# Retention scores of two heads at once, on the two row halves of the TensorE array, with the steps run over pair, key block and head

### What does this kernel compute?

```python
def hybrid_layer(x, norm_g, w_in, ..., layer):              # called for 2 layers
    proj = rms_norm(x, norm_g) @ w_in
    a = diff_attention(aq, ak, av, lam, subln_g, lam_init) * silu(az)
    c = short_conv(cx, cb, cc, conv_w) * silu(cz)
    r = retention(rq, rk, rv) * silu(rz)
    g = sigmoid(gates).reshape(b, s, 3, 1024)
    merged = sum(g[:, :, i] * (branch[i] @ w_branch[i]) for i in range(3))   # a, c, r
    return x + merged @ w_out

def retention(q, k, v):      # for each head h, written without chunks:
    # q, k rotated; out[t] = sum over s <= t of decay_h ** (t - s) * (q[t] . k[s]) / 8 * v[s]
    return rms_norm(out)     # over the 128 features of a head
```

### What was edited?

The 16 steps of a layer run over pair of heads, key block and head (`retention_step`) instead of head and key block. In an even step the score matmuls of both heads of the pair are given out together, in turns on rows 0 to 63 and 64 to 127 of the array, into banks 6 and 7; an odd step has none. With the new order heads 0 and 1 are summed after steps 7 and 8, heads 2 and 3 after 15 and 16. So the squares of head 2 move on ScalarE from step 14 to behind `gate(0, 1)`, just before those of head 3; `mean_square(2)` moves from step 15 to the end of round 0 of the merge, where `mean_square(3)` was, and that to behind the first tile of round 1.

```diff
+        def retention_step(i):
+            return 2 * (i // 8) + i % 2, i % 8 // 2
...
                 def out_squares(h):
-                    act.wait_ge(r_o_done, 16 * l + 4 * h + 4)
+                    act.wait_ge(r_o_done, 16 * l + 8 * (h // 2) + 7 + h % 2)
                     if h > 0:
                         act.wait_ge(rst_done, 4 * l + h)
...
-                    w = (NC - i % NC) * P
+                    w = (NC - retention_step(i)[1]) * P
...
-                    if 12 <= i < 15:
+                    if 12 <= i < 14:
                         out_squares(i - 12)
                 out_root(0)
                 out_root(1)
                 gate(0, 0)
                 gate(0, 1)
+                out_squares(2)
                 out_squares(3)
                 out_root(2)
                 out_root(3)
...
-                    h, w = i // NC, (NC - i % NC) * P
+                    h, j = retention_step(i)
+                    w = (NC - j) * P
...
-                    dve.wait_ge(r_s_done, n + 1)
+                    dve.wait_ge(r_s_done, 8 * l + i // 2 + 1)
...
                 for i in range(16):
                     n = 16 * l + i
-                    h, j = i // NC, i % NC
-                    qh, ql, kh, kl = turned_pair(4 + h // 2)
-                    rows = slice(HD * (h % 2), HD * (h % 2) + HD)
                     conv_free(i + 2)
                     if 8 <= i < 12:
                         branch_turn(i - 8)
-                    if i >= 2:
-                        pe.wait_ge(r_a_done, n - 1)
-                    three(bank[6 + n % 2][:, 0:(NC - j) * P], (kh[rows, cols(j)], kl[rows, cols(j)]),
-                          (qh[rows, j * P:SEQ], ql[rows, j * P:SEQ]), True, True).then_inc(r_s_done, 1)
+                    if i % 2 == 0:
+                        h, j = retention_step(i)
+                        qh, ql, kh, kl = turned_pair(4 + h // 2)
+                        if i >= 2:
+                            pe.wait_ge(r_a_done, n)
+                        for part, (a, b) in enumerate(((kh, qh), (kh, ql), (kl, qh))):
+                            for e in range(2):
+                                rows = slice(HD * e, HD * e + HD)
+                                ins = pe.matmul(bank[6 + e][:, 0:(NC - j) * P], a[rows, cols(j)], b[rows, j * P:SEQ],
+                                                start=part == 0, stop=part == 2)
+                        ins.then_inc(r_s_done, 1)
                     if i >= 1:
                         retained(i - 1)
                     if 8 <= i < 12:
                         pe.wait_ge(btl_done, 8 * l + i - 8 + 1)
-                    if i >= 13:
+                    if 13 <= i < 15:
                         mean_square(i - 13)
                     feature_tile(conv + 2 + i, bank[4 + i % 2][:, :])
                 retained(15)
...
                         feature_tile(s + jh, bank[b4 + jh][:, :])
+                        if nn == 1 and jh == 0:
+                            mean_square(3)
...
                     if nn == 0:
-                        mean_square(3)
+                        mean_square(2)
```

### What did one profiled run look like?

One profiled execution on the slowest core, in us unless ns is written; L12 is line 12 of the kernel. 1 busy time (PEld: TensorE's weight loads), 2 busy tenths in 40 slices (PEclk: granted clock), 3 DMA queues, 4 the chain that ended last, 5 costly groups with the idle time before them and its releaser, 6 DMA issues.

```text
span 2121.6 us, 24510 instructions
## 1 busy us (share of the span) xinstructions
PE 2086.3 (98%) x9944; PEld 1708.4 (81%) x9944; DVE 765.1 (36%) x1269; ACT 805.4 (38%) x1416; POOL 916.3 (43%) x468
## 2 busy tenths in 40 slices
PE   7999999999998999999999999999999999999998
PEld 6888888877788888888888877888888887788886
DVE  3111100777833111100456563711133566462112
ACT  4222222467753222213444533422233544352222
POOL 3444444246752444444344332544425443264441
PEclk9999999999999999999999999999999999999999
DMA  5333223221033333322322222323232222223231
GB/s 169 99 99 97 92 99 110 78 73 37 31 101 99 99 92 97 99 96 93 125 82 75 72 70 72 106 90 99 95 127 83 78 70 70 80 90 99 90 100 70
DMA packets 244112, 191.26 MB, mean 90 GB/s; under 512 B 6432, under 2 KB 208800, under 8 KB 243616
## 3 DMA queue, kind: packets, MB, share of 16 engines
q1 hardware_dynamic: 244000, 189.70, 28.8%
HBM read 187.58 MB, written 2.10 MB: 89 GB/s over the span
## 4 chain that ended last, share of the span: by engine, by line
PE 95%; DVE 2%; ACT 2%; issue 0%; DMA 0%; POOL 0%; SPq 0%; DVEq 0%; ACTq 0%
PE bank L1556 30%; PE bank L1557 29%; PE bank L1558 29%; PE bank L1550 3%; PE bank L1758 1%; PE bank L1924 1%; PE bank L1778 1%; PE bank L1785 1%; DVE x_tok L1096 0%; DVE xn L1093 0%; ACT junk L725 0%; DMA x_tok<-in_x 0%; ACT x_hi L705 0%; DVE xn L1114 0%; DVE xt_lo L1122 0%
## 5 line engine op out<-in xcount | busy, mean ns | idle before, releaser
L617 POOL TENSOR_TENSOR w_lo<-w_raw,w_hi 128x1024 fp32r<-128x1024 f32 x326 | 790.2, 2434 | 905.6 <-ACT w_hi L705 904.6
L1556 PE MATMUL bank<-xt_hi,w_hi 128*128 128x512 f32 (+1 forms) x1504 | 582.9, 388 | 12.0 <-DVE xt_lo L1122 10.8
L1557 PE MATMUL bank<-xt_lo,w_hi 128*128 128x512 f32 (+1 forms) x1504 | 578.0, 384 | 0.0
L1558 PE MATMUL bank<-xt_hi,w_lo 128*128 128x512 f32 (+1 forms) x1504 | 577.8, 384 | 0.0
L705 ACT ACTIVATE w_hi<-w_raw 128x1024 fp32r<-128x1024 f32 x326 | 341.6, 1053 | 247.2 <-DMA w_raw<-in_ffn_w_down 144.3
L1556 PEld LDWEIGHTS bank<-xt_hi,w_hi 128*128 128x128 f32 x1504 | 285.4, 190 | 75.9 <-DVE xt_lo L1122 12.0
L1558 PEld LDWEIGHTS bank<-xt_hi,w_lo 128*128 128x128 f32 x1504 | 285.2, 190 | 55.8
L1557 PEld LDWEIGHTS bank<-xt_lo,w_hi 128*128 128x128 f32 x1504 | 285.6, 190 | 53.6
L1556 PE MATMUL bank<-w_hi,xt_hi 128*128 128x512 f32 (+1 forms) x456 | 178.1, 391 | 0.0
L1151 DVE TENSOR_TENSOR h_raw<-bank,act_gate 128x512 f32<-128x512 f32 x44 | 30.4, 692 | 400.1 <-PE bank L1558 400.1
L1558 PE MATMUL bank<-w_hi,xt_lo 128*128 128x512 f32 (+1 forms) x456 | 174.6, 383 | 0.0
(11 more groups left out here) (289 smaller groups left out, 2895.3 us busy)
## 6 DMA issues: line engine op xcount, KB each, us to landing
w_raw<-in_w_in SPq DMA_DIRECT2D x132, 512.0 KB, 3.7
w_raw<-in_ffn_w_down SPq DMA_DIRECT2D x44, 512.0 KB, 3.5
w_raw<-in_ffn_w_gate SPq DMA_DIRECT2D x43, 512.0 KB, 3.7
w_raw<-in_ffn_w_up SPq DMA_DIRECT2D x43, 512.0 KB, 3.7
w_raw<-in_w_out SPq DMA_DIRECT2D x24, 512.0 KB, 3.5
w_raw<-in_w_branch SPq DMA_DIRECT2D x24, 512.0 KB, 3.3
w_raw<-in_w_qkv SPq DMA_DIRECT2D x16, 512.0 KB, 3.7
x_tok<-in_x SPq DMA_DIRECT2D x4, 512.0 KB, 7.0
```

Of the source, the lines that this page charges most:

```text
L617: pool.tensor_tensor(lo_slots[i], raw_slots[i], f32(hi_slots[i]), ALU.subtract).then_inc(lo_ready, 1)
L1556: pe.matmul(out_ap, ah, bh, start=first, stop=False)
L1557: pe.matmul(out_ap, ah, bl, start=False, stop=False)
L1558: return pe.matmul(out_ap, al, bh, start=False, stop=last)
```

### How fast was the old version?

| | |
|---|---|
| time, median of 3 | 2124.95 us (2124.72 to 2125.17) |
| profiled execution: time, span | 2123.4 us, 2121.6 us |
| granted TensorE clock, mean | 0.997 |
| PE busy | 2086.3 us (98%) |
| ACT, DVE, POOL busy | 805.4 us (38%), 765.1 us (36%), 916.3 us (43%) |
| chain that ended last | PE 95%, DVE 2%, ACT 2% |
| DMA, mean | 90 GB/s |

### Did it help?

Run time went up by 0.9%.

The changed kernel takes 2143.89 us (median of 4, 2143.54 to 2144.88) against 2124.84 us for the kernel before: ratio 1.009, 95% interval 1.0073 to 1.0108. It is 19 us slower. The forecast was slower, 2136.8 us with a range to 2140; the side was right, the size 7 us short. The profiled execution spans 2141.8 us.

What follows compares the result with a forecast made beforehand. TensorE was taken to bound the stage, busy for 98% of the span with 95% of the chain of waits. 2125 - 11 (scores) + 23 (late slabs) = 2137 us; predicted 2136.8 us, range 2132 to 2140, slower 0.89.

Steps and rivals of the forecast that it cites:

- The scores: Retention stage: a pair costs one trio, 0.73 us; six trios gone, 4.4 us, with row-half changes 5.6 us a layer gained.
- The two trios that give nothing: Retention stage, steps 9 and 11: the tile waits for `ba_lo` anyway, so two of eight vanished trios a layer gain nothing.
- The four waits: Merge rounds 0 and 1 wait 5.9 and 5.7 us for slabs merge+2 and merge+3: 11.6 us a layer, 23 in all.
- The other side: Merge: GpSimd has both slabs ready in time, the gain stands alone, 2114 us; chance of faster 0.07.

### Why the forecast had the side right and the size wrong

The main cause of the slowdown is the place that the change gave to the squares of heads 2 and 3. In GpSimd's program the low part of slab merge+2, which TensorE needs for round 0 of the merge behind the stage, stands behind the low part of head 2's squares, and that of merge+3, with which round 1 starts, behind head 3's. With head 2's squares put behind the last gate of the stage and head 3's behind a mean that is taken at the end of round 0, both slabs come about 6 us late in each layer: TensorE waits four times, 23.7 us, and each time goes on at half its clock, which costs 8.3 us more. With only GpSimd's order turned round, slabs first, the changed kernel took 2114.05 us instead of 2143.89 us; with only the squares and means moved and the scores left alone, the kernel before took 2156.65 us instead of 2124.41 us.

**The scores, right.** The forecast took a pair of heads for the price of one head's trio of score matmuls, counted six of the eight trios that vanish in a layer, 4.4 us, and put 1.2 us on top for the changes between 64 and 128 rows, which it had not priced: 5.6 us. The trace has the stage, from its first scores to its last product, at 106.71 us instead of 112.87 us; 0.46 us of that is the mean of head 2, moved out of it, so 5.7 us are gained in a layer, 11.4 in all. Six matmuls in turns on the two row halves were busy as long as three on one half (0.73 us each). The Trainium skill says in "TensorE: Matmul & The Clock Gate", Part 3, that matmuls on different row tiles of the array run at the same time; the trace agrees with these two numbers. The starts in the traces also price the changes of rows: a matmul of 512 columns on all rows takes 0.32 us to the next start just before a group of scores, and 0.34 us just behind one, where its like takes 0.23. That is 0.2 us a group, as the forecast's 1.2 us for six has it, and 1.6 us for the eight groups that vanish. From start to start the score matmuls of a layer took 10.50 us and now 5.29; these 5.2 us and the 1.6 us, less 1.1 us for the longer waits of the next paragraph, are the 5.7 us.

**The two trios that give nothing, right in the main.** The forecast was that in steps 9 and 11 the tile waits for `ba_lo`, the low part of a block of the attention branch, with or without scores ahead of it. After the change it waits there for 3.2 us in four times, before for 1.1 us (0.9 us in the three waits that a table of waits counts, and a fourth of 0.15 us). So 2.1 of the 2.9 us at which the four trios of these steps stand in both layers, 0.73 us each, went into longer waits.

**The four waits, right in kind and nearly in size.** The forecast had rounds 0 and 1 wait 5.9 and 5.7 us for their slabs, 11.6 us a layer, 23 in all; the traced waits are 6.2 and 5.6 us, 23.7 in all. With TensorE kept busy in the waits by matmuls whose results nobody reads, so that the clock stays up, the stretch from the last product of the stage to the first matmul with `c_hi` (the convolution branch, behind the two tiles of round 1) took 30.11 us in layer 0 instead of 17.29 us before; less the 0.46 us of the moved mean, the late slabs cost 12.4 us a layer, 24.7 in all. That is 1 us more than the waits, for the most part because a wait is counted from the end of the matmul before it and this stretch from start to start.

**The clock, left out.** This is the step that failed. The sum took it that TensorE goes on after each wait as it did before it. It doesn't: TensorE did next to nothing for 5.6 or 6.2 us, and behind that the granted clock stood at 0.50, 1.2 GHz, for 5 to 6 us in layer 0 and for 3.2 and 3.7 us in layer 1. At that level matmuls of 512 columns start 0.43 us apart, at the upper level 0.23. Round 0 of layer 0 took 8.40 us instead of 5.65. The trace of the kernel before already held such a stretch: behind a wait of 3.35 us for `xt_lo`, which ended at 644.10, the granted clock was 0.51 up to 647.20, and matmuls of 256 columns started 0.21 us apart, then 0.12. Over both layers of the changed kernel the trace puts the price of the low clock at 8.3 us, the difference to the kernel whose TensorE was kept busy in the same waits; by the median times of the two kernels (2143.89 and 2137.23 us) it is 6.7 us, and in the two profiled executions 1.3 us of difference stand ahead of the edit. The Trainium skill has this in "TensorE: Matmul & The Clock Gate", What's actually happening: the array's clock is 1.2 GHz after idling and 2.4 GHz after work. Under "Wait — 56ns, not 53.3ns?" the same page of the Trainium skill gives 426.7 ns from start to start for 512 columns at the lower level, and the trace agrees (0.43 us); at the upper level it gives 215.7 ns, where the trace has 0.23 us, and the trace decides. The Trainium skill also says in What's actually happening that "the ramp penalty is <1% of a typical kernel span". That holds here, 8.3 of 2142 us, yet it is more than the whole miss of the forecast.

**The sum.** From the traces, over both layers: 11.4 us gained, 24.7 us lost in the waits, 8.3 us lost at the low clock, 21.6 us in all. From the first scores to the first matmul with `c_hi` the traces differ by 21.7 us (282.02 against 260.33). These two agree by the way they are taken, as the 24.7 and the 8.3 us are both differences to the kernel whose TensorE was kept busy. Taken without that kernel, the 23.7 us of the table of waits and the 8.7 us by which the starts of the matmuls behind them are late, less the 11.4 us, give 21.0 us. The spans differ by 20.2 us, since the profiled execution of the changed kernel came to the stage 1.5 us earlier, in code that is the same; the medians differ by 19.05 us. With the clock in it the forecast would have been about 2145 us.

**The other side, priced right.** The forecast named as the strongest way to the other side that the two slabs were ready in time, with 2114 us. With the slabs put ahead of the squares the kernel took 2114.05 us: the price was right, the condition was not met. That it fits to 0.1 us is chance: 1.2 us went into a new wait for the squares of head 3. Turning GpSimd's order in the kernel before gave 2125.98 us, no gain, so these 10 us belong to the scores.

### What carries over to other kernels?

When a change moves work to a later place on one engine, read the program of every engine that handles its result, the ones that the diff doesn't touch first: an engine that works in order also holds back what stands behind that work, here weight slabs that have nothing to do with the squares. When a forecast has TensorE standing still for some microseconds, look in the trace of the kernel before for a stretch behind such a wait, and price the work after it by that: here four waits of 5.6 to 6.2 us brought 8.3 us of low clock more. The order of an engine with time to spare is worth a look before a gain is given up; one line of GpSimd's, which is busy for 43% of the span, was worth 30 us.

### What was not expected of the hardware?

The clock also fell once after a short wait. In the profiled execution of the kernel before with the low parts of the slabs made ahead of the squares, TensorE's wait at the start of layer 1's retention stage was 0.86 us, as in the other runs (0.8 to 0.9 us); a little behind it seven matmuls ran at 0.43 us from start to start, with a granted clock of 0.50:

```profile
1770.19 0.47 PE L1556 MATMUL bank<-turned 64*128 64x512 f32 x1 [0.86 <-ACT sub_junk L973]
...
1771.72 0.63 PE L1558 MATMUL bank<-xt_hi,w_lo 128*128 128x512 f32 x1
1772.14 0.63 PE L1556 MATMUL bank<-xt_hi,w_hi 128*128 128x512 f32 x1
...
1774.28 0.63 PE L1558 MATMUL bank<-xt_hi,w_lo 128*128 128x512 f32 x1
1774.70 0.49 PE L1556 MATMUL bank<-xt_hi,w_hi 128*128 128x512 f32 x1
```

The stage then took 114.57 us instead of 112.93 us in layer 0 of the same execution. In the other profiled runs the same wait had no such spell; the granted clock stayed at 1.00. What sets it off was not tried. And the low spell after waits of one length differs: round 0 took 8.40 us in layer 0 of the changed kernel and 7.28 us in layer 1, after waits of 6.22 us each.
